# Modulation weights and the first key products by halves of the features, transposes of the second group in four banks

### What does this kernel compute?

```python
def _modulation(cond, w_mod, b_mod):
    m = (jax.nn.silu(cond) @ w_mod + b_mod)[:, None, :]
    return jnp.split(m, 6, axis=-1)

def _modulated_norm(x, g, shift, scale):
    return _rms(x, g) * (1 + scale) + shift

def _mixer_inputs(h, w_in, q_g, k_g):
    z = h @ w_in
    p, q, k, v, gp, gn = jnp.split(z, IN_SPLITS, axis=-1)
    q = _rms(heads(q), q_g)
    k = _rms(heads(k), k_g)
    return p, q, k, heads(v), gp, gn

def _layer(x, cond, attend, ...):
    sa, ca, ga, sf, cf, gf = _modulation(cond, w_mod, b_mod)
    h = _modulated_norm(x, norm_mix_g, sa, ca)
    p, q, k, v, gp, gn = _mixer_inputs(h, w_in, q_norm_g, k_norm_g)
    na = attend(q, k, v)
    pool = _pool_mixer(p, pool_w, pool_scale)
    x = x + ga * _merge(pool, na, gp, gn, w_pool_proj, w_na_proj, w_o)
    h = _modulated_norm(x, norm_ffn_g, sf, cf)
    x = x + gf * _conv_ffn(h, w_up, ffn_conv_w, ffn_conv_b, w_down)
    return x, k, v
```

### What does the change do?

The second scale unit (u = 2, for the first 512 features) is loaded ahead of the second shift unit, the key weights' first half ahead of units 1 and 3, and the second half behind them. The vectors of the modulation are made by halves of the features. The transposition (T) and its eviction (TE) become separate steps, as do a key's transposition (K3) and its eviction (KE), and the key product of a group becomes two steps, one for each half of the contraction (KH). The second group's transposes use the four banks of the first, and norms, keys and evictions get a new order. In the plan's loop over the sample groups each T becomes T and TE, side by side; that hunk is cut.

```diff
@@ -69,20 +69,22 @@
 
 
     N, X, T = (lambda *cs: [("N", c) for c in cs]), (lambda *cs: [("X", c) for c in cs]), (lambda g, *i: [("T", (g, k)) for k in i])
-    K, KR, K3, V = (lambda c: [("K", c)]), (lambda c: [("KR", c)]), (lambda c: [("K3", c)]), (lambda c: [("V", c)])
+    TE, MOD, KH = (lambda g, *i: [("TE", (g, k)) for k in i]), (lambda *us: [("MOD", u) for u in us]), (lambda g, h: [("KH", (g, h))])
+    K, KR, K3, KE, V = (lambda *cs: [("K", c) for c in cs]), (lambda *cs: [("KR", c) for c in cs]), (lambda c: [("K3", c)]), (lambda c: [("KE", c)]), (lambda c: [("V", c)])
     R = lambda a, b: [("NR", (a, b))]
-    out = N(0, 1) + R(0, 1) + X(0, 1) + N(2, 3) + R(2, 3) + X(2, 3) + T(0, 0, 1, 2, 3) + [("MOD", 3)]
-    out += N(4, 5) + R(4, 5) + X(4, 5) + N(6, 7) + R(6, 7) + X(6, 7) + K(0) + K(1) + KR(0) + K(2) + KR(1) + T(1, 0) + K(3) + KR(2) + T(1, 1) + KR(3) + T(1, 2, 3) + K3(0)
-    out += K(4) + K3(1) + K(5) + KR(4) + K(6) + KR(5) + N(8) + K(7) + KR(6) + V(0) + KR(7) + N(9) + R(8, 9) + K3(2) + V(1) + X(8) + K3(3) + X(9) + V(2) + N(10) + K3(4) + V(3) + N(11)
-    out += R(10, 11) + K3(5) + X(10) + T(2, 0) + V(4) + X(11) + T(2, 1) + N(12) + K3(6) + V(5) + T(2, 2) + N(13) + R(12, 13) + K3(7) + X(12) + V(6) + T(2, 3) + V(7) + X(13)
+    out = N(0, 1) + R(0, 1) + X(0, 1) + MOD(0) + N(2, 3) + R(2, 3) + X(2, 3) + T(0, 0, 1, 2, 3) + MOD(2) + TE(0, 0, 1) + KH(0, 0) + MOD(1, 3) + TE(0, 2, 3) + KH(0, 1)
+    out += N(4) + K(0) + N(5) + R(4, 5) + X(4, 5) + K(1) + N(6, 7) + R(6, 7) + X(6, 7) + KR(0) + T(1, 0, 1, 2, 3) + K(2) + TE(1, 0, 1) + KR(1) + TE(1, 2, 3)
+    out += K(3) + KR(2) + KH(1, 0) + K3(0) + KH(1, 1) + N(8) + KR(3) + KE(0) + N(9) + K(4) + R(8, 9) + X(8) + K(5) + KR(4) + K(6) + X(9) + KR(5) + K(7) + KR(6)
+    out += K3(1) + V(0) + KE(1) + KR(7) + N(10) + K3(2) + V(1) + KE(2) + N(11) + R(10, 11) + K3(3) + X(10) + V(2) + KE(3) + K3(4) + V(3) + KE(4) + T(2, 0) + TE(2, 0) + X(11)
+    out += N(12) + K3(5) + V(4) + KE(5) + T(2, 1) + TE(2, 1) + N(13) + K3(6) + V(5) + R(12, 13) + KE(6) + T(2, 2) + TE(2, 2) + X(12) + K3(7) + V(6) + KE(7) + T(2, 3) + TE(2, 3) + X(13) + V(7)
...
@@ -290,7 +292,7 @@
     ps = es.enter_context(nc.psum_tensor("ps", [128, 8, 512], F32))
     psb = ps.bitcast(BF16)
     one = lambda *bs: [(b,) for b in bs]
-    banks = Turns(mod=one(0, 1, 2, 3), t0=one(4, 5, 6, 7), main1=one(0, 1, 2, 3, 4), x5=one(5), tr=one(6, 7),
+    banks = Turns(mod=one(0, 1, 4, 5), t0=one(4, 5, 6, 7), main1=one(0, 1, 2, 3, 4), x5=one(5), tr=one(6, 7),
                   Q=one(2, 1, 0), R=one(6), PP=one(3), PS=[(0, 1), (2, 3)], S=[(4, 5)], O1=one(7), O2=[(6, 7)],
                   main=one(0, 1, 2, 3), pair=[(0, 1), (2, 3)], trip=[(0, 1), (2, 3), (4, 5)],
                   uPa=one(0, 2), uPg=one(1, 3), uSa=[(4, 5)], uSg=[(6, 7)], dn=one(0, 1, 2, 3, 4, 5, 6, 7))
@@ -368,15 +370,21 @@
             src = xp[c * 128:(c + 1) * 128, :] if c < 8 else xs[(c - 8) * 128:(c - 7) * 128, :]
             e.dma_start(out=xat(c), in_=src).then_inc(*dma(xsem(c), c))
 
-        for c, u in ((0, None), (1, 0), (2, None), (3, 1), (None, 2), (None, 3)):
-            if c is not None:
-                x_load(c)
-            if u is not None:
-                mod_unit(u, u)
-
         ring.take("ring4", ("k",), (("KS.mm", (4, 3)),))
-        for half in range(2):
+
+        def k_half(half):
             e.dma_start(out=flat(R[4][:, 4 * half:4 * half + 4, :]), in_=w_in[2, :, 2048 * half:2048 * half + 2048]).then_inc(*dma("k%d" % half))
+
+        x_load(0)
+        x_load(1)
+        mod_unit(0, 0)
+        x_load(2)
+        x_load(3)
+        mod_unit(2, 2)
+        k_half(0)
+        mod_unit(1, 1)
+        mod_unit(3, 3)
+        k_half(1)
         for c in range(4, 8):
             x_load(c)
         in_unit("v", 0, 3, ("V.mm", 16))
@@ -582,22 +590,18 @@
         e.wait_ge(*at("consts"))
         e.wait_ge(*at("tables"))
         e.wait_ge(*at("init.scb"))
-        for u in (0, 1, 2):
-            mod_feat(u, "mod")
         for step, c in kv_plan:
             if step == "MOD":
                 mod_feat(c, "mod")
             elif step == "T":
-                norm_tr(c[0], c[1], "t0" if c[0] == 0 else "tr")
-            elif step == "K":
-
-                if c % 4 == 0:
-                    for half in range(2):
-                        e.wait_ge(*at("hT.act", (c // 4, 2 * half)))
-                        e.wait_ge(*at("hT.dve", (c // 4, 2 * half + 1)))
-                        e.wait_ge(*at("k%d" % half))
-                        for cc in range(c, c + 4):
-                            key_mm(cc, half)
+                norm_tr(c[0], c[1], "t0" if c[0] < 2 else "tr")
+            elif step == "KH":
+                g, half = c
+                e.wait_ge(*at("hT.act", (g, 2 * half)))
+                e.wait_ge(*at("hT.dve", (g, 2 * half + 1)))
+                e.wait_ge(*at("k%d" % half))
+                for cc in range(4 * g, 4 * g + 4):
+                    key_mm(cc, half)
             elif step == "V":
                 r = ready(("v",))
                 b = take("main1", ("V", c), ("V.vf", c))
@@ -882,10 +886,10 @@
                 a, b = c
                 e.wait_ge(*at("n.sq", b))
                 rsqrt(st_x[:, a:b + 1], st_x[:, a:b + 1], eps1, "n", b)
-            elif step == "T" and hT_act(*c):
+            elif step == "TE" and hT_act(*c):
                 g, i = c
                 cond = 0 if g < 2 else 1
-                e.wait_ge(*at("mod.G1"))
+                e.wait_ge(*at("mod.G1", i // 2))
                 e.wait_ge(*at("n.tr", c))
                 b = bank[("T",) + c]
                 n = 128 * gn(g)
@@ -902,7 +906,7 @@
             elif step == "KR":
                 e.wait_ge(*at("K.red", c))
                 rsqrt(st_k[:, c % 2, :], st_k[:, c % 2, :], eps1, "K", c)
-            elif step == "K3" and c % 2 == 0:
+            elif step == "KE" and c % 2 == 0:
                 e.wait_ge(*at("K.tr", c))
                 e.activation(out=KT_p[:, :, c * 128:(c + 1) * 128], in_=psb[:, bank[("K3", c)], 0:512].rearrange("p (j c) -> p j c", j=4),
                              func=AF.Identity).then_inc(*inc("K.KT.act", c))
@@ -1122,19 +1126,24 @@
             e.wait_ge(*at("rs", ("n", next(b for b in norm_ends if c <= b))))
             ts(xh[:, c % 8, :], xat(c), st_x[:, c:c + 1], ALU.mult).then_inc(*inc("n.xh", c))
 
-        mods_done = False
         for step, c in kv_plan:
             if step == "X":
                 norm_x(c)
-            elif step == "T":
+            elif step == "MOD":
+                mod_add(c)
+                if c >= 2:
+                    h = c - 2
+                    f = slice(4 * h, 4 * h + 4)
+                    e.wait_ge(*at("mod.add", c))
+                    for cond in range(2):
+                        ts(G1F[:, cond, f], modF[:, cond, 8 + 4 * h:12 + 4 * h], 1.0, ALU.add).then_inc(*inc("mod.G11", (h, cond)))
+                        e.wait_ge(*at("mod.G11", (h, cond)))
+                        i = tt(G1F[:, cond, f], G1F[:, cond, f], cvec[:, f], ALU.mult)
+                    i.then_inc(*inc("mod.G1", h))
+            elif step == "TE":
                 g, i = c
-                if not mods_done:
-                    for u in (0, 1, 2, 3):
-                        mod_add(u)
-                    mod_G("mod.G1", G1F, 8, 0, 3)
-                    e.wait_ge(*at("mod.G1"))
-                    mods_done = True
                 if not hT_act(g, i):
+                    e.wait_ge(*at("mod.G1", i // 2))
                     cond = 0 if g < 2 else 1
                     e.wait_ge(*at("n.tr", c))
                     b = bank[("T",) + c]
@@ -1163,7 +1172,7 @@
             elif step == "VS":
                 e.wait_ge(*at("V.mm", 8 + c))
                 e.tensor_copy(out=heads(V_s, c), in_=jod(h8(ps[:, bank[("V", 8 + c)], :]))).then_inc(*inc("VS.cp", c))
-            elif step == "K3" and c % 2:
+            elif step == "KE" and c % 2:
                 e.wait_ge(*at("K.tr", c))
                 e.tensor_copy(out=KT_p[:, :, c * 128:(c + 1) * 128], in_=psb[:, bank[("K3", c)], 0:512].rearrange("p (j c) -> p j c", j=4)).then_inc(*inc("K.KT.dve", c))
             elif step == "R1":
```

More of the change, by code:

```diff
@@ L78, in _kv_plan @@
     for g in (2, 3, 4):
-        nxt = [("T", (g + 1, i)) for i in range(4)] if g < 4 else [None] * 4
+        nxt = [T(g + 1, i) + TE(g + 1, i) for i in range(4)] if g < 4 else [[]] * 4
         s = 3 * (g - 2)
         more = [N(14), N(15) + R(14, 15) + X(14), X(15) + N(16), R(16, 16) + X(16)] if g == 2 else [[]] * 4
-        out += [("KS", (g, 0))] + more[0] + [("KS", (g, 1))] + [("R1", (g, 0)), nxt[0], ("VS", s), nxt[1]] + more[1] + [
-                ("KS", (g, 2)), ("R1", (g, 1)), nxt[2], ("VS", s + 1), nxt[3]] + more[2] + [
+        out += [("KS", (g, 0))] + more[0] + [("KS", (g, 1))] + [("R1", (g, 0))] + nxt[0] + [("VS", s)] + nxt[1] + more[1] + [
+                ("KS", (g, 2)), ("R1", (g, 1))] + nxt[2] + [("VS", s + 1)] + nxt[3] + more[2] + [
@@ L84, in _kv_plan @@
```

(2 more changed lines are left out.)

### Where does the old version spend its time?

One profiled execution on the slowest core, in us unless ns is written; L12 is line 12 of the kernel. 1 busy time (PEld: TensorE's weight loads), 2 busy tenths in 40 slices (PEclk: granted clock), 3 DMA queues, 4 the chain that ended last, 5 costly groups with the idle time before them and its releaser, 6 DMA issues.

```text
span 815.3 us, 14253 instructions; the slowest of 8 cores (809.7 to 815.3 us)
## 1 busy us (share of the span) xinstructions
PE 729.2 (89%) x4670; PEld 419.2 (51%) x4740; DVE 471.2 (58%) x712; ACT 362.4 (44%) x620; POOL 225.7 (28%) x248
## 2 busy tenths in 40 slices
PE   0356999997789999999898989999999999999997
PEld 0223455554445555565676456655555555544443
DVE  3045573468736755653535689888888888311112
ACT  3065355784464445422443664565565556100000
POOL 4124502420100010015252533443334444233320
PEclk9998899998899999999999999999999999999999
DMA  8998552397495775239629634722222222213111
GB/s 188 167 268 230 170 104 47 53 124 124 80 159 108 149 118 107 53 49 219 168 38 219 121 69 72 136 53 53 52 53 53 53 41 53 51 52 104 65 65 65
DMA packets 31146, 84.65 MB, mean 104 GB/s; under 512 B 7010, under 2 KB 16610, under 8 KB 25444
## 3 DMA queue, kind: packets, MB, share of 16 engines
q0 software_dynamic: 18432, 70.85, 46.3%
q1 hardware_dynamic: 12644, 12.89, 5.0%
HBM read 128.89 MB, written 10.49 MB: 171 GB/s over the span
## 4 chain that ended last, share of the span: by engine, by line
PE 78%; DMA 5%; issue 5%; DVE 5%; ACT 5%; POOL 2%; DVEq 0%; ACTq 0%; POOLq 0%
PE ps L841 17%; PE ps L860 14%; PE ps L845 9%; PE ps L752 6%; DMA sb_xin_b<-xp 5%; PE ps L778 4%; PE ps L765 3%; PE ps L804 3%; PE ps L641 2%; PE ps L716 2%; PE ps L619 2%; PE ps L630 2%; PE ps L731 2%; PE ps L605 2%; PE ps L695 1%
## 5 line engine op out<-in xcount | busy, mean ns | idle before, releaser
L1054 DVE SCALAR_TENSOR_TENSOR sb_tab<-ps,sb_cvec,sb_tab 128x510 f32<-128x510 f32 (+1 forms) x264 | 196.5, 749 | 30.6 <-ACT sb_tab L1038 12.2
L841 PE MATMUL ps<-sb_hT_p,sb_ring 128*128 128x512 bf16 x682 | 151.3, 379 | 1.8 <-DVE sb_tab L1054 0.6
L1038 ACT ACTIVATE sb_tab<-ps,sb_cvec 128x512 f32<-128x512 f32 x132 | 102.4, 777 | 94.5 <-PE ps L841 61.4
L506 POOL TENSOR_TENSOR sb_actT<-sb_tab 128x512 bf16<-128x512 f32 x66 | 84.0, 1272 | 147.7 <-ACT sb_tab L1019 147.7
L860 PE MATMUL ps<-sb_ring,sb_actT 128*128 128x512 bf16 x517 | 113.4, 379 | 0.6
L841 PEld LDWEIGHTS ps<-sb_hT_p,sb_ring 128*128 128x128 bf16 x704 | 68.6, 98 | 78.9 <-issue 0.8
L860 PEld LDWEIGHTS ps<-sb_ring,sb_actT 128*128 128x128 bf16 x528 | 51.7, 98 | 62.1
L845 PE MATMUL ps<-sb_hT_s,sb_ring 128*128 128x258 bf16 x704 | 81.0, 273 | 1.0 <-DVE sb_tab L1054 1.0
L845 PEld LDWEIGHTS ps<-sb_hT_s,sb_ring 128*128 128x128 bf16 x704 | 68.3, 97 | 14.7 <-issue 1.3
L1046 DVE TENSOR_TENSOR sb_ybuf<-ps,sb_GF 128x512 f32<-128x512 f32 x24 | 16.6, 692 | 93.3 <-PE ps L860 93.3
L962 ACT ACTIVATE sb_PT<-ps 128x514 bf16<-128x514 f32 (+1 forms) x72 | 44.3, 615 | 56.4 <-PE ps L716 55.8
(11 more groups left out here) (190 smaller groups left out, 1026.5 us busy)
## 6 DMA issues: line engine op xcount, KB each, us to landing
sb_ring<-w_mod POOLq DMA_DIRECT2D x12, 1024.0 KB, 12.3
sb_ring<-w_in POOLq DMA_DIRECT2D x11, 1024.0 KB, 16.3
sb_ring<-w_up POOLq DMA_DIRECT2D x11, 1024.0 KB, 9.9
sb_ring<-w_pn POOLq DMA_DIRECT2D x4, 1024.0 KB, 11.5
sb_xres_p<-xp POOLq DMA_DIRECT2D x8, 512.0 KB, 11.2
sb_ring<-w_down POOLq DMA_DIRECT2D x4, 1024.0 KB, 8.0
yp<-sb_ybuf SPq DMA_DIRECT2D x16, 256.0 KB, 2.0
sb_EB<-eb POOLq DMA_DIRECT2D x4, 708.0 KB, 12.2
```

What stands on the lines that cost most here:

```text
L506: e.tensor_tensor(out=dst, in0=tab[:, s, 0, :], in1=tab[:, s, 1, :], op=ALU.mult).then_inc(*inc("act.T", k))
L841: i = e.matmul(ps[:, b, :], lhsT=r[:, kc, o0:o0 + 128], rhs=hT_p[:, kc, t * 512:(t + 1) * 512], start=kc == 0, stop=kc == 7)
L1038: e.activation(out=dst, in_=src, func=AF.Identity, scale=cvc[:, ch, 1:2], bias=cvc[:, ch, 3:4]).then_inc(*inc("cv.%s0" % nm, k))
L1054: return e.scalar_tensor_tensor(out=out, in0=a, scalar=s, in1=b, op0=op0, op1=op1)
```

### How long did it take before?

| what | value |
|---|---|
| time, median of 3 runs | 816.05 us (815.96 to 816.84) |
| profiled execution | 816.81 us, span of its slowest core (core 4) 815.3 us |
| spans of the eight cores | 809.7 to 815.3 us |
| PE (TensorE) busy | 729.2 us, 89% |
| DVE (VectorE) busy | 471.2 us, 58% |
| ACT (ScalarE) busy | 362.4 us, 44% |
| POOL (GpSimd) busy | 225.7 us, 28% |
| chain that ended last | PE 78%, DMA 5%, issue 5%, DVE 5%, ACT 5%, POOL 2% |

### What happened to the run time?

About level: a run takes 0.49% less time than it did.

The changed kernel takes 812.12 us (median of 4 runs, 811.66 to 813.03) against 816.13 us for the kernel before in the same session: 0.9951 of it, with a 95% interval of 0.9933 to 0.9968. That is 4.0 us less. The profiled execution took 813.03 us; its slowest core is core 3 with a span of 811.5 us, where before it was core 4 with 815.3 us.

The account below looks back on a forecast made before the run. The prediction took loads to bound the start until 52.4 us and TensorE to be packed from 98.5 us on. Gains of 4 us at the second key products and 2 us behind them took 816.05 to about 810: 810.2 us, range 806.5 to 815.0.

Parts of the forecast that it names:

- the 4 us forecast for the second key products: Second group's key products, behind the loads: start at about 60.5 instead of 64.56 us, 4 us earlier.
- the 2 us forecast behind them: From 72.2 to 90.0 us, behind the second key products: about 2 us of TensorE's 6.4 us idle time removed.
- with four banks those 5.1 us go: Second group's transposes: TensorE's waits of 2.76 and 2.30 us for evictions vanish with four banks instead of two.
- that term: The forecast gain at the second key products: start at about 60.5 instead of 64.56 us, 4 us.
- The cost of about 1 us set against it: First group's key norms standing between the second group's evictions on ScalarE and VectorE: about 1 us lost.
- the start is bound by loads: Start of the program: the last prompt tile's load, queued at 9.04 us, holds the chain until 52.4 us.
- point stays: End of the last prompt tile's load, 52.4 us: unchanged, since the reordered loads move the same bytes.
- should remove about 2 us of that idleness: From 72.2 to 90.0 us: evictions later than their transposes, beside other work, cut about 2 of 6.4 us idle.
- Whatever brings the sample keys forward should reach the end almost whole: From 98.5 us on TensorE is busy 38.22 of 38.50 us, so earlier sample keys shorten the kernel almost fully.
- Worth little by itself: First group's key products: half go into TensorE's waits for weights, the rest end at about 52 instead of 53.6 us.
- The rival: Before the sample keys: key norms ahead of evictions and GpSimd's buffers cost some 2 us, 818 us; slower given 0.08.

### Why was the prediction right, and where its steps failed?

The prediction was 810.2 us in a range of 806.5 to 815.0; 812.12 us was measured. Direction and place were right, the sum was 2 us too large, two of its steps were wrong, and others held only in part. That the time fell so near was in part luck: the 4 us forecast for the second key products came to 4.8 to 5.7 us by another way, and the 2 us forecast behind them came out as about 2 us lost.

The change has three parts that were run apart: the new order of norms, keys and evictions, the four banks of the second group's transposes, and the loads, modulation and first key products by halves.

**The main cause of the gain: the second group's evictions no longer stand behind key norms, and four banks let their transposes run ahead of them.** In the kernel before, ScalarE began to evict the second group's transposed features at 57.99 and 61.88 us and VectorE at 61.77 and 64.02 us, between sums and norms of the first group's keys; in the changed kernel ScalarE at 56.60 and 58.47 us and VectorE at 57.46 and 59.25 us (slowest cores). From the square of the last prompt tile to the end of the second key products it took 18.84 us before, 13.33 us after (medians of eight cores), and 18.95 us with the banks alone. With the new order alone it took 15.38 us, but that flatters the order, which puts two key squares ahead of this tile's square and so delays it. Counted from the start of the fifth prompt tile's square, which stands ahead of both and on most cores waits for its load, it took 24.5 us before, 24.9 us with the banks alone, 23.0 us with the order alone, 20.9 us with order and banks but no halves, and 19.9 us with the whole change. So the order is worth 1.5 us there, the banks 2.1 us on top of it and the halves 1.0 us on top of both; without the order the banks are worth nothing there. Up to the sample keys the order alone gains nothing (50.1 us both ways), order and banks 2.3 us, and the whole change 3.1 us.

About half of what the banks are worth is in the key products themselves. In the changed kernel with two banks the 32 products took 8.6 us, with four 7.9 us (medians); the granted clock over them was 0.79 and 1.00 on the slowest cores.

**The step "with four banks those 5.1 us go" failed.** The prediction read TensorE's waits of 2.76 and 2.30 us in front of the transposes as a shortage of banks. With the four banks alone put into the kernel before, the transposes ran through, and TensorE waited 5.28 us behind them instead, for the same evictions: the key products started at 63.68 us, against 63.54 before (medians). The wait was one for the reader's queue, and in the old order the banks only decided where on TensorE it showed. The Trainium skill, Perfetto Trace Analysis, section Tensor Engine Instruction (MATMUL, LD_WEIGHTS), says that the queues of ScalarE, VectorE and GpSimd are strictly first in, first out; this trace agrees for VectorE, which evicted at 61.85 us what was transposed before 58 us, behind a key norm at 61.25 us.

**The size of that term was nearly right, for another reason.** The second key products were forecast 4 us earlier, and on the slowest cores started 5.7 us earlier (64.56 to 58.82 us), in the medians 4.8. The cost of about 1 us set against it was there, but in another place: key squares ahead of the tile squares. With the order alone ScalarE waited 0.2 to 2.4 us there for the first key product, in front of a tile's square that on seven of eight cores then waited for no load; in the changed kernel, where the halves bring that product forward, it waited 0.05 to 1.2 us.

**The step "the start is bound by loads", and that this "point stays", held in time only.** On the slowest core of before the load of the last prompt tile held the chain until 52.4 us. In the changed kernel loads hold it only until the fifth tile, at 47.3 us, and ScalarE's queue sets when the last tile's square ends, at 53.25 us against 52.70 (medians).

**The step that evictions standing later than their transposes "should remove about 2 us of that idleness" had the wrong sign.** From the end of the second key products to the sample keys it took 25.07 us before and 27.48 us after; a second profile of the changed kernel shows 26.75. It is the new order that lengthens this stretch: it took 27.1 us with the order alone, 26.5 us without the halves, 26.9 us without the four banks, and 25.1 us with the four banks alone. TensorE waits 4.99 us in one piece for the eviction of the second transposed key, which VectorE reaches behind the norm of the seventh key and the first values, while the key transposes share one bank; before, it waited 4.48 us one key transposition later. With that eviction put six steps earlier in VectorE's queue the wait came back as 3.51 and 2.05 us at the next two key transposes, and the stretch took 25.93 us. So one eviction is not the whole of it, and what sets the stretch isn't settled. The 5.5 us won ahead of it (72.06 to 66.59 us) arrive as 3.3 us at the sample keys in the medians, and as 4.0 us on the slowest cores (98.3 to 94.3 us).

**"Whatever brings the sample keys forward should reach the end almost whole" was right on the slowest cores, but not in the medians.** On the slowest cores the keys start 4.0 us earlier and the span ends 3.8 us earlier; from the sample keys to the first query product it takes 36.4 us in both (98.32 to 134.75 and 94.33 to 130.75 us), and the granted clock from 137 to 260 us is 0.93 in both. In the medians of the cores the keys start 3.3 us earlier and the span ends 1.4 us earlier (811.4 to 810.0 us): from the sample keys to the end it takes 714.2 us before and 715.9 us after, at a lower granted clock. Between 137 and 260 us the granted clock was 0.93 or 0.94 on six cores of the changed kernel and on three of before, and 0.97 on the rest.

**"Worth little by itself", said of bringing half of the first key products forward, was only partly right.** From the fifth tile's square to the end of the second key products the halves are worth 1.0 us. The times don't settle it: without the halves the kernel took 0.9973 of before, with them 0.9959 and 0.9951, and the intervals overlap.

The rival, 2 us slower because of GpSimd's two key buffers, did not come; what it named, key work in the way of the evictions, stood there before, and the change moved most of it.

Two times don't follow the sample keys, and in the profiles the difference lies behind these keys. The four banks alone lowered the time by 1.5 us with sample keys no earlier: none of their cores took more than 715.1 us from there to the end, and three of before took 716.9 us. The earlier eviction of one key gave 814.36 us, against 812.62 us for the change on another chip, with its sample keys as early: two of its cores took 718.1 and 718.2 us to the end at a granted clock of 0.92 between 137 and 260 us, the lowest of all profiles. Two things stay open: what sets the stretch between the second key products and the sample keys, and why the granted clock behind the sample keys differs between kernels and cores.

### What carries over to other kernels?

When an engine waits for a buffer to be emptied, look first at where the emptying stands in the reader's queue: more buffers only help once the reader gets to it early. A step that is put early for one consumer also blocks what stands behind it on every other engine, so check each engine's queue for an instruction that would wait at the head of ready work. Count a gain from an event that the change can't move, and at the next packed stretch, not where the wait vanishes: here 5.5 us became 3.3, and the order alone, 3.5 us better from the last tile's square on, gained nothing at the sample keys.

### What did the runs show of the hardware that was not expected?

The slowest core is also picked by TensorE's clock, long after the change. From the start of its sample keys to its end, core 2 of the changed kernel takes 714.2 us (806.3 less 92.1) and core 3 717.2 us (811.5 less 94.3). The stretch from 190 to 200 us on core 3 and then on core 2, and one of the products in it (columns as before):

```profile
190.00:200.00 10.00, 7.31 (x71) 4.77 (x69) 8.51 (x14) 3.69 (x8) 0.00 (x0) 0.83 1.01 164
...
195.09 3.53 PE L692 MATMUL ps<-sb_hT_s,sb_ring 128*128 128x265 bf16 x16 [2.69 <-DVE sb_Q_s L1058]
```

```profile
190.00:200.00 10.00, 7.31 (x108) 5.28 (x104) 9.42 (x14) 4.70 (x10) 0.00 (x0) 1.00 0.79 121
...
192.89 1.98 PE L692 MATMUL ps<-sb_hT_s,sb_ring 128*128 128x265 bf16 x16 [2.69 <-DVE sb_Q_s L1058]
```

The same 16 products behind the same wait of 2.69 us take 3.53 us on one core and 1.98 us on the other, with granted clocks of 0.83 and 1.00 in the stretch. Over the products alone the granted clock is 0.53 and 1.00: the lower level of 1.2 GHz but for the first few on one core, 2.4 GHz on the other. The Trainium skill, TensorE: Matmul & The Clock Gate, section What's actually happening, says that the gate lets through either half or all of the pulses of a 2.4 GHz clock; these two granted clocks agree.

In all 64 cores of the eight profiles the time from the sample keys to the end goes with the granted clock between 137 and 260 us: 713.8 to 714.3 us on cores with 0.97, 714.9 to 716.0 us with 0.96 or 0.94, 716.3 to 717.2 us with 0.93, and 718.1 to 718.2 us with 0.92. In the profile of before, cores 1, 4 and 6 have 0.93 and the others 0.97, and the three are its slowest, 813.8 to 815.3 us against 809.7 to 811.5. It moves a core's end by some 3 us, as much as most of the differences studied here, so differences of about 1 us between kernels are read from distances between events and not from the times.
